# Gated recurrence of a two-block transformer: projection units reordered, level steps prepared one unit ahead and begun at the end of the fifth unit

### Which function is being tuned?

```python
h = rms_norm(x, mix_norm[l])
q, f, i, gate = split_cols(h @ c_w_in[o_i], C_SPLITS)      # 1024 x 4096
o = hgrn2(q, f, i, lb_all[l])
o = rms_norm(o, c_out_norm[o_i]).reshape(bsz, seq, C_WIDTH)
x = x + (o * jax.nn.silu(gate)) @ c_w_out[o_i]             # 1024 x 1024

def hgrn2(q, f, i, lb):
    q = jax.nn.silu(q)
    g = lb + (1.0 - lb) * jax.nn.sigmoid(f)
    k = 1.0 - g
    log_g = jnp.log(g)
    ...                                                    # in chunks of tokens
    def step(S, xs):
        qb, kb, ib, lgb = xs
        b = jnp.cumsum(lgb, axis=-2)
        inter = jnp.einsum('bhtd,bhde->bhte', qb * jnp.exp(b), S)
        diff = b[:, :, :, None, :] - b[:, :, None, :, :]
        decay = jnp.where(causal, jnp.exp(jnp.where(causal, diff, 0.0)), 0.0)
        a = jnp.einsum('bhtd,bhtsd,bhsd->bhts', qb, decay, kb)
        intra = jnp.einsum('bhts,bhse->bhte', a, ib)
        ...
```

### What does the change do?

- The input units run in the order f0 f1 q0 q1 g0 f2 f3 g1 q2 q3 i0 i1 i2 i3 g2 g3, and the work that belongs to each is moved with it. Their results rotate through three PSUM banks instead of four.
- The level steps are spread over the units 4 to 15 by a table, and lie in three PSUM banks instead of two. VectorE and ScalarE prepare the steps of unit u + 1 in their turn of unit u (difference and exponential run two steps ahead, the pick three steps behind), with six buffers h_e instead of three.
- The difference of a step is one instruction of 512 columns instead of two of 256, and so is the weighing, for which h_q and h_k now lie in one tile. The exponential is two instructions of 256 columns, one with scale -1, instead of one of 512. At level 1 ScalarE copies the scores that VectorE picked.
- The products of the heads, their norms and their turning are moved to other units: the last pair is multiplied in the middle of unit 16 and turned at the end of unit 17.

```diff
--- before.py
+++ after.py
@@ -43,6 +43,9 @@
     _at += _width
 N_CONST = _at
 LEVELS = (128, 64, 32, 16, 8, 4, 2, 1)
+
+E_BUFFERS = 6
+LEVEL_GROUPS = {4: (0, 2), 5: (1, 1), 6: (1, 1), 7: (1, 2), 8: (1, 1), 9: (1, 1), 10: (1, 2), 11: (1, 2), 12: (1, 2), 13: (1, 2), 14: (2, 2), 15: (1, 2)}
 
 
 MIX, FFN, MIX2, MEM2, FFN2, LB = 0, 16, 32, 48, 64, 80
@@ -176,9 +179,11 @@
     ab_pT = [at(f"ab_pT{n}", [P, 384]) for n in range(4)]
 
     place[0] = ground
-    h_q, h_k, h_b, h_g = (at(n, [P, C_HEADS, T]) for n in ("h_q", "h_k", "h_b", "h_g"))
+    h_kq = at("h_kq", [P, 2, C_HEADS, T])
+    h_k, h_q = h_kq[:, 0, :, :], h_kq[:, 1, :, :]
+    h_b, h_g = at("h_b", [P, C_HEADS, T]), at("h_g", [P, C_HEADS, T])
     h_i, h_gate = at("h_i", [P, TT, D]), at("h_gate", [P, TT, D])
-    h_e = [at(f"h_e{n}", [P, 2 * T]) for n in range(3)]
+    h_e = [at(f"h_e{n}", [P, 2 * T]) for n in range(E_BUFFERS)]
     h_cross, h_square = at("h_cross", [P, C_HEADS, P]), at("h_square", [P, 512])
     lb, lbc, lb_m, lb_s = (at(n, [P, 2 * C_HEADS]) for n in ("lb", "lbc", "lb_m", "lb_s"))
     o_gain = at("o_gain", [P, P])
@@ -254,16 +259,25 @@
     OUT_BANKS = {1: (0, 1, 2, 3), 2: (0, 1, 6, 7), 3: (0, 1, 6, 7)}
     TURN_BANK = {1: 4, 2: 2, 3: 2}
 
-    HGRN_UNITS = [(name, j) for name in "fqig" for j in range(4)]
+    HGRN_UNITS = [(name, int(j)) for name, j in ("f0 f1 q0 q1 g0 f2 f3 g1 q2 q3 i0 i1 i2 i3 g2 g3".split())]
     STEPS = len(LEVELS) + 1
-    O_BANK = (6, 7, 6, 6)
-
-    def groups_of(u):
-
-        if not 6 <= u <= 16:
-            return []
-        return [(g // 8, [STEPS * (g // 8) + g % 8] + ([STEPS * (g // 8) + 8] if g % 8 == 7 else []))
-                for g in range(3 * (u - 6), min(3 * (u - 5), 32))]
+    ALL_STEPS = 4 * STEPS
+    O_BANK = (6, 7, 6, 5)
+    OT_BANK = (7, 7, 7, 6)
+
+    def level_bank(i):
+
+        return 3 + i % 3 if i < 33 else 4 + (i + 1) % 2
+
+    def steps_of(u):
+
+        first = sum(sum(n) for v, n in LEVEL_GROUPS.items() if v < u)
+        todo = []
+        for n in LEVEL_GROUPS.get(u, (0, 0)):
+            todo.append([i for g in range(first, first + n)
+                         for i in ([STEPS * (g // 8) + g % 8] + ([STEPS * (g // 8) + 8] if g % 8 == 7 else []))])
+            first += n
+        return todo
 
     def diff_count(i):
 
@@ -697,7 +711,7 @@
         ring_banks = [(0, 1, 2, 3)]
 
         def bank4():
-            ring[0] = (ring[0] + 1) % 4
+            ring[0] = (ring[0] + 1) % len(ring_banks[0])
             return ring_banks[0][ring[0]]
 
         for name, n in (("ab_q", 2), ("ab_k", 2)):
@@ -780,8 +794,8 @@
         def level(i):
 
             p, n = divmod(i, STEPS)
-            e = h_e[i % 3]
-            f, o = fill(("level", i), 4 + i % 2)
+            e = h_e[i % E_BUFFERS]
+            f, o = fill(("level", i), level_bank(i))
             pe.wait_ge(level_ready, 8 * p + min(n, 7) + 1)
             if n == 0:
                 for h in range(2):
@@ -816,28 +830,28 @@
         def heads_turned(p):
 
             emptied(("o", p))
-            f, o = fill(("oT", p), 7)
+            f, o = fill(("oT", p), OT_BANK[p])
             for e in range(2):
                 for t in range(TT):
                     last = pe.transpose(o[:, e * T + t * P:e * T + (t + 1) * P],
                                         h_gate[:, t, (2 * p + e) * P:(2 * p + e + 1) * P], ident)
-            last.then_inc(bank_full[7], 1)
-
+            last.then_inc(bank_full[f.bank], 1)
+
+        ring_banks[0] = (0, 1, 2)
         accs = []
         for u in range(20):
-            groups = groups_of(u)
+            middle, end = steps_of(u)
 
             def between():
 
-                for _, todo in groups[:1]:
-                    for i in todo:
-                        level(i)
-                for p, slot in ((0, 10), (1, 12), (3, 17)):
-                    if u == slot:
-                        heads_out(p)
-                for p, slot in ((0, 15), (3, 18)):
-                    if u == slot:
-                        heads_turned(p)
+                for i in middle:
+                    level(i)
+                if u == 15:
+                    heads_turned(0)
+                if u == 16:
+                    heads_out(3)
+                if u == 17:
+                    heads_turned(2)
 
             if u >= 16:
                 out_unit(1, u - 16, 3, accs, between)
@@ -847,14 +861,15 @@
                 unit(FIRST[name, 1, j], (name, 1, j), bank4(), xn_high, xn_low, between=between)
             if u == 0:
                 spread_rstd(2)
-            for _, todo in groups[1:]:
-                for i in todo:
-                    level(i)
-            if u == 14:
-                heads_out(2)
-            for p, slot in ((1, 15), (2, 17)):
+            for i in end:
+                level(i)
+            for p, slot in ((0, 10), (1, 12), (2, 14)):
                 if u == slot:
-                    heads_turned(p)
+                    heads_out(p)
+            if u == 15:
+                heads_turned(1)
+            if u == 17:
+                heads_turned(3)
         ffn(1, 3, None)
 
 
@@ -1240,20 +1255,25 @@
             if n > 6 or i >= 4 * STEPS:
                 return
             act.wait_ge(diff_ready, diff_count(i))
-            e = h_e[i % 3]
-            if n:
-                act.activation(e[:, :], e[:, :], ACT.Exp).then_inc(lexp_ready, 1)
+            e = h_e[i % E_BUFFERS][:, :].rearrange("p (b s m) -> p b s m", s=2, m=LEVELS[n])
+            late = e if n else h_b[:, 2 * p:2 * p + 2, :].rearrange("p h (s m) -> p h s m", s=2)
+            act.activation(e[:, :, 1, :], late[:, :, 1, :], ACT.Exp)
+            act.activation(e[:, :, 0, :], e[:, :, 0, :], ACT.Exp, scale=-1.0).then_inc(lexp_ready, 1)
+
+        def drain(i):
+
+            p, n = divmod(i, STEPS)
+            if i < 0 or n > 1:
                 return
-            e4 = e[:, :].rearrange("p (h t n) -> p h t n", h=2, t=2)
-            b4 = h_b[:, 2 * p:2 * p + 2, :].rearrange("p h (t n) -> p h t n", t=2)
-            act.activation(e4[:, :, 1, :], b4[:, :, 1, :], ACT.Exp)
-            act.activation(e4[:, :, 0, :], e4[:, :, 0, :], ACT.Exp).then_inc(lexp_ready, 1)
-
-        def cross(p):
-
-            o, empty = full(("level", STEPS * p))
-            act.activation(h_cross[:, 2 * p:2 * p + 2, :], o[:, 0:2 * P].rearrange("p (h t) -> p h t", h=2),
-                           ACT.Copy).then_inc(empty, 1)
+            o, empty = full(("level", i))
+            if n == 0:
+                act.activation(h_cross[:, 2 * p:2 * p + 2, :], o[:, 0:2 * P].rearrange("p (h t) -> p h t", h=2),
+                               ACT.Copy).then_inc(empty, 1)
+                return
+            if p == 0:
+                act.wait_ge(att_clear, 1)
+            att = h_att[0:64, 4 * P * p:4 * P * (p + 1)].rearrange("p (c s m) -> p c s m", c=4, s=2)
+            act.activation(att[:, :, 1, :], o[0:64, 0:4 * 64].rearrange("p (c m) -> p c m", c=4), ACT.Copy).then_inc(empty, 1)
 
         def heads_square(p):
 
@@ -1275,66 +1295,65 @@
                            ACT.Copy).then_inc(yh_ready, 1)
 
         for u in range(20):
-            groups = groups_of(u)
-            for p, todo in groups:
-                i = todo[-1]
-                level_exp(i + 1)
-            for p, todo in groups:
-                if todo[0] % STEPS == 0:
-                    cross(p)
-            for p, slot in ((0, 10), (1, 12), (2, 15), (3, 17)):
+            def silu(tile, names, done):
+
+                for name, j in names:
+                    emptied((name, 1, j))
+                act.activation(tile, tile, ACT.Silu).then_inc(done, 1)
+
+            for p, slot in ((0, 11), (1, 13), (2, 15)):
                 if u == slot:
                     heads_square(p)
+            if u == 3:
+                silu(h_q[:, 0:4, :], (("q", 0), ("q", 1)), q_silu)
             if u == 15:
+                heads_root(2, 3, 3)
                 heads_high(0)
+            if u == 16:
+                heads_high(1)
+                heads_square(3)
+                heads_root(3, 4, 4)
             if u == 17:
-                heads_root(3, 4, 4)
+                heads_high(2)
+                heads_high(3)
+            for todo in steps_of(u + 1):
+                for i in todo:
+                    level_exp(i + 2)
+                    drain(i - 3)
+            if u == 13:
+                heads_root(0, 2, 2)
             if u < 19:
                 high(base + u + RING)
             if u < 16:
                 name, j = HGRN_UNITS[u]
-            if u < 4:
-                emptied(("f", 1, u))
-                pair = slice(2 * u, 2 * u + 2)
+            for j in (u,) if u < 2 else (2, 3) if u == 6 else ():
+                emptied(("f", 1, j))
+                pair = slice(2 * j, 2 * j + 2)
                 link(act.activation(h_b[:, pair, :], h_b[:, pair, :], ACT.Sigmoid))
                 if u == 0:
                     act.wait_ge(lb_ready, 1)
```

(131 more changed lines are left out.)

### What does the profiler show before the change?

The page is one execution under the profiler, slowest core; times in us unless marked ns, Lnnn a source line. Parts: engine busy times, 40 slices in busy tenths (PEclk is TensorE's granted clock), DMA queues, the critical chain, the costliest instruction groups (busy, mean ns, idle before and its releaser), DMA issues.

```text
span 1468.4 us, 23721 instructions
## 1 busy us (share of the span) xinstructions
PE 1349.2 (92%) x9657; PEld 1248.0 (85%) x9657; DVE 918.3 (63%) x1296; ACT 692.3 (47%) x891; POOL 22.2 (2%) x41
## 2 busy tenths in 40 slices
PE   6977999999978976889999899999999999999996
PEld 6977799999878875779998888789999888899996
DVE  4467458777766664377778665565566655565554
ACT  4335455544674443364445564553333555533332
POOL 3000000000000000100000000000000000000000
PEclk9889999999989988899999999999999999999998
DMA  9525054555462222335554534355555443455550
GB/s 299 169 83 172 1 174 152 201 192 193 130 193 87 87 85 80 134 125 185 184 196 145 172 116 132 101 170 181 191 179 193 146 139 119 155 180 196 173 198 29
DMA packets 172394, 221.57 MB, mean 151 GB/s; under 512 B 6240, under 2 KB 156096, under 8 KB 172192
## 3 DMA queue, kind: packets, MB, share of 16 engines
q1 hardware_dynamic: 169856, 215.39, 44.5%
q0 software_dynamic: 2128, 5.01, 1.0%
q10 hardware_dynamic: 336, 0.12, 0.0%
HBM read 219.44 MB, written 1.06 MB: 150 GB/s over the span
## 4 chain that ended last, share of the span: by engine, by line
PE 79%; DVE 9%; ACT 8%; issue 4%; DMA 0%; ACTq 0%; DVEq 0%
PE bank L354 24%; PE bank L355 23%; PE bank L356 23%; ACT whigh L1028 4%; DVE wlow L1428 2%; PE bank L592 1%; PE bank L797 1%; PE bank L632 1%; PE bank L618 1%; DVE score L1679 1%; DVE conv_b L1555 1%; ACT xs L1051 1%; PE bank L772 1%; PE bank L550 1%; PE bank L428 1%
## 5 line engine op out<-in xcount | busy, mean ns | idle before, releaser
L1428 DVE TENSOR_TENSOR wlow<-raw,whigh 128x2048 fp32r<-128x2048 f32 (+1 forms) x203 | 461.5, 2283 | 299.0 <-ACT whigh L1028 298.4
L1028 ACT ACTIVATE whigh<-raw 128x2048 fp32r<-128x2048 f32 (+1 forms) x203 | 384.5, 1905 | 404.5 <-PE bank L356 402.4
L354 PE MATMUL bank<-xn_high,whigh 128*128 128x256 f32 x1928 | 551.5, 286 | 7.3 <-issue 3.6
L355 PE MATMUL bank<-xn_low,whigh 128*128 128x256 f32 x1928 | 547.3, 284 | 0.0
L356 PE MATMUL bank<-xn_high,wlow 128*128 128x256 f32 x1928 | 547.0, 284 | 0.0
L354 PEld LDWEIGHTS bank<-xn_high,whigh 128*128 128x128 f32 x1928 | 371.5, 193 | 13.8 <-issue 7.8
L355 PEld LDWEIGHTS bank<-xn_low,whigh 128*128 128x128 f32 x1928 | 371.6, 193 | 1.4
L356 PEld LDWEIGHTS bank<-xn_high,wlow 128*128 128x128 f32 x1928 | 371.5, 193 | 0.0
L354 PE MATMUL bank<-whigh,g_high 128*128 128x512 f32 x352 | 140.1, 398 | 9.5 <-DVE y_low L1479 6.4
L355 PE MATMUL bank<-wlow,g_high 128*128 128x512 f32 x352 | 139.0, 395 | 0.0
L356 PE MATMUL bank<-whigh,g_low 128*128 128x512 f32 x352 | 138.4, 393 | 0.0
(11 more groups left out here) (257 smaller groups left out, 1399.4 us busy)
## 6 DMA issues: line engine op xcount, KB each, us to landing
raw<-in_ffn_w_up SPq DMA_DIRECT2D x44, 1024.0 KB, 5.2
raw<-in_w_gate_up SPq DMA_DIRECT2D x44, 1024.0 KB, 5.1
raw<-in_ffn_w_down SPq DMA_DIRECT2D x22, 1024.0 KB, 4.9
raw<-in_w_down SPq DMA_DIRECT2D x22, 1024.0 KB, 4.8
raw<-in_c_w_in SPq DMA_DIRECT2D x16, 1024.0 KB, 5.4
raw<-in_ab_w_in SPq DMA_DIRECT2D x14, 1024.0 KB, 5.2
raw<-in_w_in_fox SPq DMA_DIRECT2D x10, 1024.0 KB, 5.3
raw<-in_w_in_moba SPq DMA_DIRECT2D x10, 1024.0 KB, 5.2
```

The lines of the kernel that those rows point to most:

```text
L354: pe.matmul(o, lh, rh, start=start, stop=False)
L355: pe.matmul(o, lh, rl, start=False, stop=False)
L1028: act.activation(whigh[s][:, 0:w], raw[s][:, 0:w], ACT.Copy).then_inc(w_high, 1)
L1428: dve.tensor_tensor(wlow[s][:, 0:w], raw[s][:, 0:w], whigh[s][:, 0:w].bitcast(F), ALU.subtract).then_inc(w_low, 1)
```

### How fast was the old version?

| what | value |
|---|---|
| time, median of 3 runs | 1468.35 us (1467.82 to 1469.86) |
| the profiled execution, its own time | 1470.16 us |
| its span in the trace | 1468.4 us |
| mean granted TensorE clock | 0.966 |
| TensorE (PE) busy | 1349.2 us, 92% |
| VectorE (DVE) busy | 918.3 us, 63% |
| ScalarE (ACT) busy | 692.3 us, 47% |
| mean DMA rate | 151 GB/s |

### What did the forecast say?

TensorE bounds the layer, but not all the time: it stands still for 42.8 us. Removing 36 us of gaps plus 10 us of slow-clock matmul time makes 46 us, so 1422 us, range 1411 to 1437 us.

### Faster or slower?

Faster: a run takes 2.2% less time than it did.

The changed kernel takes 1435.68 us (1434.54 to 1436.71) beside 1468.09 us for the kernel before in the same comparison, a ratio of 0.9777 (95% interval 0.9760 to 0.9793): 32.4 us faster. The span of the profiled execution falls from 1468.4 to 1434.9 us.

The account below looks back on a forecast made before the run.

Parts of the forecast that it names:

- a lead of one unit for the level steps: Level steps in the layer: prepared one unit ahead, so nearly all of TensorE's 31.8 us of waits for weighing should go.
- heads that finish sooner: Output units at the layer's end: all steps through by the last input unit, so most of 9.5 us of waits goes.
- the 31.8 us: TensorE's waits in the layer for a level step's weighing, which VectorE does only after the same turn's weight split.
- The term of the clock: Layer's matmuls: the low clock goes with the gaps; of 10 and 13 us lost, 10 us count as matmul time.
- the 7 us of gaps that would stay: TensorE in the layer: 7 us of the 42.8 us of gaps kept, so 36 us go.
- The two gaps that I named: Within the 7 us kept: first steps waiting for the scan, and first product of heads directly following its unit i0.
- The way to the other side: VectorE's picks, three steps behind, delay weight splits: TensorE waits about 4 us in 12 units, 1472 us; slower 0.03.

### Why the direction was right and the gain too large

**What the prediction said.** TensorE stood still for 42.8 us in the layer; a lead of one unit for the level steps, and heads that finish sooner, would leave 7 us of that; with the gaps 10 us of slow matmuls would go; the sum was 46 us, 1422 us. Measured were 32.4 us, 1435.68 us, within the range and near its upper end.

**The main cause of the gain is the lead.** Before, VectorE weighed the steps of a unit in the turn in which TensorE was already at that unit; TensorE waited 31.8 us for it in the layer, and 2.6 us after the change. With the preparation put back into its own turn and all else kept, the kernel took 1454.9 us, 19.2 us more than the changed one. With the lead, its buffers and the merged instructions but the old order of units, the old start and the old places of the heads it took 1443.3 us, 24.9 us less than the kernel before, and of the waits for the weighing only the first, 7.1 us, was left. The earlier start with the new order is the smaller part, worth 7.6 us beside the lead. It took the waits for y_low, the low part of the finished heads, away (9.5 us before, 9.5 us with the lead in the old order, 1.5 us in the new order without the lead). The first wait took both to go: 8.3 us before, 7.1 us with the lead in the old order, 6.1 us in the new order without the lead, 1.5 us now. With the old instructions of a step the kernel took 1437.4 us, so the merging gave at most 2 us.

**What the steps were late for was read too narrowly.** The prediction put the 31.8 us down to the weight split of the same turn. In VectorE's program the split closes the turn before, and it waits for ScalarE's split, which waits until TensorE is through with a unit. In the kernel before, a turn of this kind looks so on VectorE:

```profile
469.15 2.29 DVE L1428 TENSOR_TENSOR wlow<-raw,whigh 128x2048 fp32r<-128x2048 f32 x1 [2.44 <-ACT whigh L1028]
...
472.37 0.42 DVE L1780 TENSOR_TENSOR h_e<-h_e,h_k 128x256 f32<-128x256 f32 x1
```

Six waits of TensorE, 9.4 us together, lie right behind such a split. The two largest of the later ones lie behind the norms and the gating of finished heads, which stand ahead of the steps in their turn:

```profile
530.19 1.29 DVE L1821 TENSOR_TENSOR h_gate<-h_gate,o_gain 128x512 f32<-128x512 f32 x2 [0.85 <-ACT h_gate L1328]
...
532.11 2.16 DVE L1833 SCALAR_TENSOR_TENSOR h_gate<-bank,o_rms,h_gate 128x128 f32<-128x128 f32 x8
...
535.19 0.42 DVE L1780 TENSOR_TENSOR h_e<-h_e,h_k 128x256 f32<-128x256 f32 x1
```

```profile
535.76 1.19 PE L788 MATMUL bank<-h_e 128*128 128x128 f32 x4 [7.48 <-DVE h_e L1780]
...
563.61 1.94 PE L797 MATMUL bank<-h_e 128*128 128x64 f32 x8 [5.32 <-DVE h_e L1780]
```

They are 12.8 us together. The first wait, 8.3 us, lies behind the scan of 4.8 us and what follows it, and 1.2 us lie behind a pick. With the lead in the old order all of these but the first were gone, whatever had made the steps late, and the gating showed 2.8 us of wait under its own name.

**The term of the clock came out, in part by luck.** I had said that 10 us of matmul time would be given back; TensorE's busy time in the layer fell from 169.47 to 159.83 us, 9.6 us. The granted clock of the layer rose from 0.89 to 0.94. But the 10 us were meant for a layer with 7 us of gaps, and 17.8 us stayed. In the one profiled execution with 7.0 us of gaps (of the kernel with the first heads one unit later, the gates split and the gating moved) the busy time was 154.4 us, 15.1 us less than before: for the gaps that I forecast, the term was 5 us too small. By the Trainium skill, page "TensorE: Matmul & The Clock Gate", section "What's actually happening", the clock has only two levels, full and half, and which one holds follows how busy the array has lately been. The trace agrees with the two levels. Twin rows of the same product in the changed kernel show it, right behind a wait of 5.3 us:

```profile
492.43 1.19 PE L827 MATMUL bank<-h_i,xs 128*128 128x128 f32 x4 [5.30 <-ACT h_i L1343]
...
493.85 0.63 PE L827 MATMUL bank<-h_i,xs 128*128 128x128 f32 x2
494.27 0.64 PE L826 MATMUL bank<-h_i,h_cross 128*128 128x128 f32 x2
```

and without a wait ahead of it:

```profile
512.84 0.39 PE L827 MATMUL bank<-h_i,xs 128*128 128x128 f32 x2
513.07 0.39 PE L826 MATMUL bank<-h_i,h_cross 128*128 128x128 f32 x2
```

The starts lie 0.42 us apart in the first case and 0.23 us in the second, with a granted clock of 0.50 (from 493.8 to 494.9 us) and 1.00 (from 512 to 514 us): 1.2 GHz and 2.4 GHz.

**The step that failed is the 7 us of gaps that would stay.** The profile has 17.8 us (177.6 less 159.8), so 25.0 us went and not 36. The two gaps that I named were there: the first steps cost 2.6 us, the product of the first heads behind unit i0 5.3 us, together 7.9 us. Two that I had not seen cost as much again, 5.2 us for a bank that ScalarE had to copy out and 2.7 us for the gating of the first heads, and the rest, 2 us, is small gaps, most of it at the end of the layer. With the lead in the old order of units the waits of 5.3 and 5.2 us were absent, so these two came with the new order and not with the lead alone. The error was to compare averages: VectorE had 125.6 us of work in the layer, 6.3 us for a unit (119.0 us after the change), less than the 8 to 9 us of TensorE, and from that I took it that the others would keep up. But a lead of one unit is only worth its length, and single turns are longer. In the timeline of ScalarE in the changed kernel, the gates of f2 and f3 lie between two weight splits:

```profile
449.04 1.90 ACT L1043 ACTIVATE whigh<-raw 128x2048 fp32r<-128x2048 f32 x1
450.96 1.28 ACT L1332 ACT_TABLE_LOAD   x1
...
457.01 1.28 ACT L1348 ACT_TABLE_LOAD   x1
458.30 1.06 ACT L1348 ACTIVATE h_b<-h_g 128x1024 f32<-128x1024 f32 x1
459.38 1.28 ACT L1260 ACT_TABLE_LOAD   x1
...
461.92 1.90 ACT L1043 ACTIVATE whigh<-raw 128x2048 fp32r<-128x2048 f32 x1
...
469.88 0.36 ACT L1270 ACTIVATE h_cross<-bank 128x256 f32<-128x256 f32 x1
```

The splits are 12.9 us apart, 11.0 us of it other work. Behind the second one stand, in order, VectorE's split, its scan of 2.4 us and the difference that ScalarE's next exponential needs; the copy h_cross, which frees the bank that TensorE waits for, comes at 469.88 us, and TensorE has waited from 465.1 to 470.3 us. With the gates split over two turns and the scan moved by one, this wait was 0.8 us; with the gates and the scan as they are and only the first heads moved, it was 5.2 us again.

**The expected gain is there once the three waits go, in part of the executions.** With the first product of heads moved one unit later the kernel took 1428.7 us, 7.0 us less. With the gates split alone it took 1434.4 us, 1.2 us less, because the wait for i0 grew from 5.3 to 8.8 us. With these two and the gating of the first heads ahead of the weight split, two of four executions took 1417 us, 19 us less, and the profiled one of them had a clock of 1.00 over 120 us of the layer and 7.0 us of gaps. So the gaps of the forecast were within reach, and what lay between them and the 17.8 us measured were these waits; that the 19 us are more than the 13.7 us that were missing is the clock term, 5 us larger than I had it. The other two executions took 1433 us at a lower clock, which is not explained.

**The way to the other side did not happen.** I had feared picks that hold up the weight split at every unit, with 4 us of wait in each of twelve. VectorE did wait for TensorE ahead of its picks, 12.4 us in six times, but no matmul of a unit in the layer waited for a weight split.

### What carries over to other kernels?

When work is prepared ahead for the engine that bounds the time, size the lead by the longest turn of each helping engine between two of its obligatory jobs, not by its mean load: here 6 us of mean load stood beside single turns of 13 us. Look for functions of different tables and serial chains in one turn, and for a product that needs the result of the unit directly ahead of it. Waits in a row hide each other: taking one away may only lengthen the next (1.2 us gained from a wait of 5.2 us), while one whose removal leaves the next wait as it was pays in full and more (7.0 us for 5.3 us; the next one stayed at 2.7 us). And look at what else stands ahead of the late work in a helper's turn: here two waits of 7.5 and 5.3 us bore the name of the weighing and lay behind the gating of finished heads.

### What did the runs show of the hardware?

The granted clock falls with a wait of some 5 us: the slice of ten microseconds in which the wait ended had a granted clock of 0.67 or 0.69 in the changed kernel, and 1.00 where the wait was absent. Taking away one wait of 5.3 us gained 7.0 us.

ScalarE loaded a table between the logarithm and the exponential, at 459.38 us, for 1.28 us, with the next ACTIVATE right behind it at 460.67 us. The Trainium skill, page "ScalarE: Activation LUTs", section "Table sets: the hidden batching unit", names a set that holds both functions and counts one load for ln and then exp. This trace differs, there are two loads (457.01 and 459.38 us), and the measurement decides; the section's rule is to group calls by table set. That one turn has three loads, 3.8 us, with calls of the sigmoid, the logarithm and the exponential; no run here grouped them in another way.
